# Two transformer blocks in one launch: input squares ahead of the modulation, tile pairs as the modulation units come, bias steps behind them

**Trace summary.** The page is one execution under the profiler, slowest core; times in us unless marked ns, Lnnn a source line. Parts: engine busy times, 40 slices in busy tenths (PEclk is TensorE's granted clock), DMA queues, the critical chain, the costliest instruction groups (busy, mean ns, idle before and its releaser), DMA issues.

```text
span 2404.9 us, 37105 instructions
## 1 busy us (share of the span) xinstructions
PE 2273.7 (95%) x15890; PEld 2118.0 (88%) x15890; DVE 1617.3 (67%) x2050; ACT 1183.0 (49%) x1403; POOL 0.2 (0%) x4
## 2 busy tenths in 40 slices
PE   6999899999899899999998999899899999998997
PEld 5787788888798789999888999799789999998997
DVE  7987799999695457546556664695458445656764
ACT  1534477777453344534754444353344535845442
POOL 0000000000000000000000000000000000000000
PEclk8999899999999899999999999899899999999999
DMA  7454399999454234434334354354234444343552
GB/s 295 144 189 145 133 372 373 369 369 376 177 178 158 88 105 161 170 126 158 123 106 158 141 177 174 116 182 140 106 108 173 159 157 142 120 143 141 180 182 95
DMA packets 62325, 427.45 MB, mean 178 GB/s; under 512 B 7632, under 2 KB 9936, under 8 KB 11728
## 3 DMA queue, kind: packets, MB, share of 16 engines
q1 hardware_dynamic: 62160, 425.06, 48.6%
HBM read 423.99 MB, written 1.05 MB: 177 GB/s over the span
## 4 chain that ended last, share of the span: by engine, by line
PE 85%; DVE 9%; ACT 3%; issue 2%; DMA 0%; SPq 0%; ACTq 0%; DVEq 0%
PE banks L1790 59%; PE banks L1808 9%; PE quad L1808 5%; ACT area_y_rounded L653 2%; DVE area_y L2265 2%; PE single L1524 1%; DVE slot_rounded L982 1%; PE quad L461 1%; PE single L573 1%; PE quad L524 1%; PE quad L560 1%; PE quad L548 1%; PE quad L508 1%; DVE slot_rounded L2295 1%; PE quad L563 1%
## 5 line engine op out<-in xcount | busy, mean ns | idle before, releaser
L1790 PE MATMUL banks<-spare_rounded,slot_rounded 128*128 128x272 f32 (+1 forms) x2176 | 628.0, 289 | 0.0
L1790 PE MATMUL banks<-spare_rounded,area_y_rounded 128*128 128x272 f32 (+1 forms) x1504 | 443.9, 295 | 12.8 <-DVE hn_rounded L971 12.8
L1790 PE MATMUL banks<-area_x_rounded,slot_rounded 128*128 128x272 f32 (+1 forms) x1568 | 446.7, 285 | 0.0
L1790 PE MATMUL banks<-hn_rounded,area_y_rounded 128*128 128x272 f32 (+1 forms) x1504 | 436.2, 290 | 0.0
L1790 PEld LDWEIGHTS banks<-spare_rounded,slot_rounded 128*128 128x128 f32 x2176 | 417.2, 192 | 0.0
L982 DVE TENSOR_TENSOR slot_rounded<-slot,area_y_rounded 128x2048 fp32r<-128x2048 f32 x118 | 269.8, 2290 | 211.0 <-ACT area_y_rounded L653 210.5
L1790 PEld LDWEIGHTS banks<-spare_rounded,area_y_rounded 128*128 128x128 f32 x1504 | 290.6, 193 | 16.8 <-DVE hn_rounded L971 13.6
L1790 PEld LDWEIGHTS banks<-area_x_rounded,slot_rounded 128*128 128x128 f32 x1568 | 296.4, 189 | 0.0
L1790 PEld LDWEIGHTS banks<-hn_rounded,area_y_rounded 128*128 128x128 f32 x1504 | 290.4, 193 | 0.1
L653 ACT ACTIVATE area_y_rounded<-slot 128x2048 fp32r<-128x2048 f32 x118 | 223.9, 1906 | 48.4 <-PE banks L1790 48.4
L982 DVE TENSOR_TENSOR slot_rounded<-slot,area_x_rounded 128x2048 fp32r<-128x2048 f32 x52 | 119.0, 2292 | 93.1 <-ACT area_x_rounded L653 93.0
(11 more groups left out here) (545 smaller groups left out, 5239.8 us busy)
## 6 DMA issues: line engine op xcount, KB each, us to landing
slot<-in_units_second SPq DMA_DIRECT2D x236, 1024.0 KB, 4.8
slot<-in_units_moe SPq DMA_DIRECT2D x100, 1024.0 KB, 4.9
slot<-in_units_first SPq DMA_DIRECT2D x32, 1024.0 KB, 4.9
spare<-in_units_moe SPq DMA_DIRECT2D x20, 1024.0 KB, 5.0
spare<-in_units_first SPq DMA_DIRECT2D x6, 1024.0 KB, 5.1
slot<-in_units_second SPq DMA_DIRECT2D x8, 768.0 KB, 4.2
slot<-in_units_first SPq DMA_DIRECT2D x2, 576.0 KB, 3.7
h<-in_x SPq DMA_DIRECT2D x1, 1024.0 KB, 8.3
```

The source lines that it names most:

```text
L1790: ins = nc.tensor.matmul(out, weights[w], x[a], start=start and i == 0, stop=stop and i == 2, **kw)
```

**Starting point.**

- time, median of 3: 2410.71 us
- profiled execution, time: 2406.68 us
- its span: 2404.9 us
- granted TensorE clock, mean: 0.971
- busy PE, DVE, ACT: 2273.7, 1617.3, 1183.0 us
- chain that ended last: PE 85%, DVE 9%, ACT 3%, issue 2%

**Reference program.**

```python
mod = jnp.einsum('bd,de->be', jax.nn.silu(c), w_ada[l]) + b_ada[l]
sh1, sc1, g1, sh2, sc2, g2 = [m[:, None, :] for m in jnp.split(mod, 6, axis=-1)]
h = _rms(x, norm1_g[l]) * (1.0 + sc1) + sh1
proj = h @ w_in[l]
c_q, c_kv, k_pe, dq, dk, dv = jnp.split(proj, IN_SPLITS, axis=-1)
...
# in _diff_attn, for each block of queries
bucket = _rel_bucket(positions[:, None, :] - qpos[:, :, None])
bias = jnp.moveaxis(rel_bias[bucket], -1, 1).astype(jnp.float32)
s = jnp.where(key_chunk[None, :] <= qc[:, None], s + bias[:, :, None], -jnp.inf)
```

**Change tried.** x is loaded ahead of the first unit, with a semaphore of its own, and TensorE sums its squares ahead of all modulation units. The frequencies move from the early constants to the first parameters, so the angles wait for no constants. The differences of bucket values come from 3 instructions in place of 30, the first bias step writes the table by itself, and the mask `chunks` is added in one instruction later. Ahead of the pairs stand 2 bias steps in place of 8, and behind pair 0 and pair 1 one each; of the other four, two are put ahead of `read_ada(8)` and two into the attention loop. `weights_low(0)` is moved from ahead of pair 2 to behind its `h1`, `weights_low(1)` and ScalarE's `weights_high` between and behind the pairs. The late loads follow the twelfth unit in place of the sixth.

```diff
@@ first_sync
+    (x_to, x_of), (const_to, const_of) = m.early_loads
+    sp.dma_start(x_to, x_of).then_inc(m.loaded_x.sem, 16)
     load(0)
-    for to, of in m.early_loads:
-        sp.dma_start(to, of).then_inc(m.loaded_early.sem, 16)
+    sp.dma_start(const_to, const_of).then_inc(m.loaded_early.sem, 16)
     for u in range(1, SLOTS):
         load(u)
-    for to, of in m.late_loads:
-        sp.dma_start(to, of).then_inc(m.loaded_late.sem, 16)
     for u in range(SLOTS, len(first.units)):
         load(u)
+        if u == first.w_in[3]:
+            for to, of in m.late_loads:
+                sp.dma_start(to, of).then_inc(m.loaded_late.sem, 16)
@@ first_tensor
-    for n, u in enumerate(ADA_EARLY):
+    pe.wait_ge(s.x_squared.sem, 1)
+    for k in range(KT):
+        ins = nc.tensor.matmul(m.quad[:, 1536:1536 + SEQ], m.ones[:, :], m.sq1[:, k, :], start=(k == 0), stop=(k == KT - 1))
+    tick(ins, s.x_stat)
+    for u in ADA_EARLY:
         ada_rows(u)
-        if n == 1:
-            pe.wait_ge(s.x_squared.sem, 1)
...
@@ first_scalar
-    act.wait_ge(m.loaded_early.sem, 16 * 2)
+    act.wait_ge(m.loaded_x.sem, 16)
     tick(f(m.sq1, m.x, ACT.Square), s.x_squared)
...
-    weights_high(0)
     for pair in range(KT // 2):
...
         tick(f(m.h1_high[:, both, :], m.h1[:, both, :], ACT.Copy), s.h1_high)
-    weights_high(1)
-    weights_high(2)
+        for n in ((), (0,), (1,), (2,))[pair]:
+            weights_high(n)
@@ first_vector
-    for b in range(2):
-        tick(ts(m.angle[:, b, :], m.inv_freq, m.pos[:, b:b + 1], None, ALU.mult), s.dve1_step)
+        tick(ts(m.angle[:, b, :], p1("inv_freq", 0, MLA_ROPE // 2), m.pos[:, b:b + 1], None, ALU.mult), s.dve1_step)
...
-    for i, (_, bucket) in enumerate(BUCKET_STARTS):
-        tick(tt(m.steps[:, 4 * i:4 * i + 4], p1("rel_bias", 4 * bucket, 4), p1("rel_bias", 4 * before, 4), ALU.subtract), s.dve1_step)
...
+    reach(steps.pop(0))
+    for h in range(DIFF_HEADS):
+        tick(ts(m.bias[:, h, :], m.reached[:, 0, :], step(0, h), p1("rel_bias", 4 * 15 + h), ALU.mult, ALU.add), s.dve1_step)
+    settle()
+    bias_steps(1)
+    v.wait_ge(m.loaded_early.sem, 16)
+    settle()
+    tick(tt(m.bias, m.bias, m.chunks.unsqueeze(1).to_broadcast([128, DIFF_HEADS, SCORES]), ALU.add), s.dve1_step)
...
-    bias_steps(4)
...
     link(tt(m.h1, m.x, m.root1.unsqueeze(1).to_broadcast([128, KT, SEQ]), ALU.mult))
-    bias_steps(4)
     for pair in range(KT // 2):
-        if pair == 2:
-            weights_low(0)
...
+        if pair < 2:
+            bias_steps(1)
+        elif pair == 2:
+            weights_low(0)
         v.wait_ge(s.h1_high.sem, pair + 1)
         tick(tt(m.h1_low[:, both, :], m.h1[:, both, :], m.h1_high[:, both, :].bitcast(F32), ALU.subtract), s.h1_low)
+        if pair == 3:
+            weights_low(1)
...
-    weights_low(1)
     weights_low(2)
...
-    bias_steps(1)
+    bias_steps(3)
     read_ada(8)
...
         if i < 7:
-            bias_steps(1)
+            bias_steps(2 if i in (2, 5) else 1)
             settle()
```

More of the change, by code:

```diff
@@ L190 @@
     PAR += _n
-CONST_FIELDS = [("inv_freq", 16), ("chunks", 384), ("first_of", 4), ("ident", 128), ("later", 128), ("causal", PACKED), ("strict", PACKED),
+CONST_FIELDS = [("chunks", 384), ("first_of", 4), ("ident", 128), ("later", 128), ("causal", PACKED), ("strict", PACKED),
                 ("lag", PACKED), ("cos", T), ("sin", T)]
-CONST_EARLY = 16 + 384 + 4 + 128
+CONST_EARLY = 384 + 4 + 128
 CONST_AT, CONST = {}, 0
@@ L1370 @@
                ("dq_g", 1), ("dk_g", 1), ("lambdas", 4), ("subln", 1), ("rel_bias", BUCKETS * DIFF_HEADS),
-               ("b_router", ROUTER), ("w_router", KT * ROUTER), ("c", KT), ("q_rope", MLA_ROPE), ("k_rope", MLA_ROPE)]
+               ("b_router", ROUTER), ("w_router", KT * ROUTER), ("c", KT), ("q_rope", MLA_ROPE), ("k_rope", MLA_ROPE), ("inv_freq", MLA_ROPE // 2)]
 PAR1_AT, PAR1 = {}, 0
@@ L1536, in first_tensor @@
     pe.wait_ge(s.silu_c_ready.sem, 1)
-    for n, u in enumerate(ADA_EARLY):
-        ada_rows(u)
-        if n == 1:
-            pe.wait_ge(s.x_squared.sem, 1)
-            for k in range(KT):
-                ins = nc.tensor.matmul(m.quad[:, 1536:1536 + SEQ], m.ones[:, :], m.sq1[:, k, :], start=(k == 0), stop=(k == KT - 1))
-            tick(ins, s.x_stat)
+    pe.wait_ge(s.x_squared.sem, 1)
[3 more added lines that the diff above has]
+    for u in ADA_EARLY:
+        ada_rows(u)
     def low_ready(unit):
@@ L2226, in first_vector @@
     link(copy(m.pos[:, :], m.pos_int[:, :]))
[L2227 to L2231, removed]
+    for q, (a, n) in enumerate(((0, 128), (128, 256))):
+        tick(ts(m.rel[:, a:a + n], m.pos[:, 2:2 + n], m.pos[:, q:q + 1], None, ALU.subtract), s.dve1_step)
+    for at, of, before, n in ((0, 0, 1, 15), (15, 17, 0, 1), (16, 18, 17, 14)):
+        tick(tt(m.steps[:, 4 * at:4 * (at + n)], p1("rel_bias", 4 * of, 4 * n), p1("rel_bias", 4 * before, 4 * n), ALU.subtract), s.dve1_step)
     for b in range(2):
-        tick(ts(m.angle[:, b, :], m.inv_freq, m.pos[:, b:b + 1], None, ALU.mult), s.dve1_step)
+        tick(ts(m.angle[:, b, :], p1("inv_freq", 0, MLA_ROPE // 2), m.pos[:, b:b + 1], None, ALU.mult), s.dve1_step)
     settle()
@@ L2245, in first_vector, with step, reach @@
     tick(ts(m.angle2, m.angle2, limit, -limit, ALU.min, ALU.max), s.angles_ready)
-    for q, (a, n) in enumerate(((0, 128), (128, 256))):
-        tick(ts(m.rel[:, a:a + n], m.pos[:, 2:2 + n], m.pos[:, q:q + 1], None, ALU.subtract), s.dve1_step)
-    before = 15
-    for i, (_, bucket) in enumerate(BUCKET_STARTS):
-        tick(tt(m.steps[:, 4 * i:4 * i + 4], p1("rel_bias", 4 * bucket, 4), p1("rel_bias", 4 * before, 4), ALU.subtract), s.dve1_step)
[L2253 to L2256, removed]
+    def step(i, h):
+        bucket = BUCKET_STARTS[i][1]
+        at = 4 * (bucket if bucket < 15 else bucket - 2) + h
+        return m.steps[:, at:at + 1]
     steps = list(range(len(BUCKET_STARTS)))
+    def reach(i):
+        link(ts(m.reached[:, i % 2, :], m.rel, float(BUCKET_STARTS[i][0]), None, ALU.is_ge))
     def bias_steps(n):
         for i in [steps.pop(0) for _ in range(n)]:
-            start = BUCKET_STARTS[i][0]
-            link(ts(m.reached[:, i % 2, :], m.rel, float(start), None, ALU.is_ge))
+            reach(i)
             for h in range(DIFF_HEADS):
-                tick(stt(m.bias[:, h, :], m.reached[:, i % 2, :], m.steps[:, 4 * i + h:4 * i + h + 1], m.bias[:, h, :], ALU.mult, ALU.add), s.dve1_step)
+                tick(stt(m.bias[:, h, :], m.reached[:, i % 2, :], step(i, h), m.bias[:, h, :], ALU.mult, ALU.add), s.dve1_step)
+    reach(steps.pop(0))
[6 more added lines that the diff above has]
+    tick(tt(m.bias, m.bias, m.chunks.unsqueeze(1).to_broadcast([128, DIFF_HEADS, SCORES]), ALU.add), s.dve1_step)
+    tick(copy(m.acs_parts, m.zeros[0:48, 0:T]), s.dve1_step)
+    tick(copy(m.pick, m.ident[0:48, 0:16]), s.dve1_step)
+    settle()
+    tick(copy(m.pick[32:48, :], m.ident[32:48, 32:48]), s.dve1_step)
     v.wait_ge(s.lambda_exps.sem, 1)
@@ L2668, in program @@
         m = Memory()
-        (m.inv_freq, m.chunks, m.first_of, m.ident, m.later, m.causal, m.strict, m.lag, m.cos, m.sin) = (
+        (m.chunks, m.first_of, m.ident, m.later, m.causal, m.strict, m.lag, m.cos, m.sin) = (
             const_sb[:, CONST_AT[name][0]:CONST_AT[name][1]] for name, _ in CONST_FIELDS)
@@ L2912, in program @@
         m.gather_read = gather_read
-        m.loaded, m.loaded_early, m.loaded_late, stored = Signal(sem("loaded")), Signal(sem("loaded_early")), Signal(sem("loaded_late")), sem("stored")
+        m.loaded_x, m.loaded, m.loaded_early, m.loaded_late, stored = Signal(sem("loaded_x")), Signal(sem("loaded")), Signal(sem("loaded_early")), Signal(sem("loaded_late")), sem("stored")
         m.early_loads = ((m.x, x), (const_sb[:, 0:CONST_EARLY], const[:, 0:CONST_EARLY]))
@@ L2995, in constants @@
     c["cos"], c["sin"] = np.cos(angle), np.sin(angle)
-    freq = np.float32(ROPE_BASE) ** (-np.arange(MLA_ROPE // 2, dtype=np.float32) / np.float32(MLA_ROPE // 2))
-    c["inv_freq"] = np.tile(freq[None, :], (128, 1))
     c["chunks"] = np.concatenate([np.where(np.arange(n)[None, :] // 64 <= (q + k[:, None]) // 64, 0.0, MASKED)
@@ L3076, in first_parameters @@
 def first_parameters(i):
+    freq = np.float32(ROPE_BASE) ** (-np.arange(MLA_ROPE // 2, dtype=np.float32) / np.float32(MLA_ROPE // 2))
     row = lambda a: np.tile(a.reshape(1, -1), (128, 1))
@@ L3087, in first_parameters @@
          "w_router": np.concatenate([i["w_rg"][0], i["w_re"][0]], axis=1).reshape(KT, 128, ROUTER).transpose(1, 0, 2).reshape(128, -1),
-         "c": columns_of(i["c"][0])}
+         "c": columns_of(i["c"][0]), "inv_freq": row(freq)}
     return packed(PAR1_FIELDS, PAR1_AT, PAR1, v)
```

**After the run.** The kernel needs nearly the same time, 0.31% less.

The changed kernel takes 2402.26 us (median of 6 runs, 2399.76 to 2407.38) against 2410.86 us (median of 6, 2406.78 to 2413.88): 8.6 us less, ratio 0.9969, interval 0.9955 to 0.9984. The forecast was 2398 us with a range of 2392 to 2405.

The account below looks back on a forecast made before the run. Waits decide the first 60 us, with VectorE, then TensorE, back to back afterwards. A start 16 us earlier, less 3.2 us for displaced bias steps, gives 12.8 us gained: 2398 us, range 2392 to 2405.

Parts of the forecast that it names:

- the head: First 60 us: eight early units end about 43 us, VectorE's second low weight tile begins about 47, 16 us earlier.
- TensorE's gap: 12.56 us idle after the early modulation units; products of the first three pairs, about 4.2 us, would close it.
- two steps ahead of the first late modulation read: Two displaced bias steps, 5.1 us, meet 4.33 us of VectorE idle time there: 0.8 us lost.
- the price of a step in the attention loop: Two displaced bias steps there, each 2.5 us against 1.34 us of idle time: 1.2 us lost each.
- strongest case for a slower kernel: Sum of squares holds TensorE at start, loop loses four steps, VectorE late: 5 us net, 2416 us; slower 0.02.

**Why the prediction was right on the direction and too high on the gain.**

**The main cause.** The kernel became 8.6 us faster (2410.86 to 2402.26 us) because VectorE gets through the head of the first block 15.2 us sooner, so that TensorE no longer stands idle for 12.56 us there (its longest wait between 44 and 82 us now is 0.5 us). It became no more than 8.6 us faster because two of the steps that build the bias table and were moved out of the head now stand in the attention loop, where they cost 6 to 7 us: with these two left out the changed kernel took 2395.43 us, 6.8 us less, and with two such steps added to the kernel before it took 2417.4 us against 2411.3, 6.1 us more.

**Right: the head.** The prediction followed VectorE and TensorE through the first 60 us, and had the last of the eight early modulation units at 43 us (measured 43.9), the second low part of a weight tile, which VectorE made from 63.11 us on, at 47 us (47.95), and so a start 16 us earlier (15.16). The squares of x start at 8.50 us instead of 7.7, which is most of the difference. The products of the first three pairs of feature tiles closed TensorE's gap as said.

**Which part brought it wasn't said, and isn't what the description of the change suggests.** Of the 15.16 us by which that low part starts earlier:

- 4.66 us are the displaced bias steps: with all steps put back where they were it started at 52.61 us.
- 6.55 us are VectorE's wait for the early constants, 6.82 us in the kernel before (the row below): with the steps back in front and that wait put back too it started at 59.16 us, and the time rose by 7.0 us, from 2399.73 to 2406.73.
- The other 3.95 us (63.11 - 59.16) are what is left. Rows that fit it: the bucket differences take 0.41 us in 3 instructions, against 2.27 us in 30 (the rows of L2252 and L2230 below, VectorE before and after), and 1.11 us of waiting for ScalarE ahead of that tile are gone. They weren't tried apart, and neither were the early sum of squares with the steps in front, the new places of the weight tiles and the later place of the late loads.

```profile
11.26 0.29 DVE L2228 CAST acs_parts_rounded<-mt 48x272 fp32r<-48x272 f32 x1 [6.82 <-DMA const_sb<-in_const]
...
14.81 2.27 DVE L2252 TENSOR_TENSOR work<-cpad 128x4 f32<-128x4 f32 x30
```

```profile
5.13 0.41 DVE L2230 TENSOR_TENSOR work<-cpad 128x60 f32<-128x60 f32 x3
```

The shares depend on the order in which parts are taken away. With the displaced steps in place, putting the wait for the constants back costs 0.37 us there, and loading and summing x behind the first units 0.66 us, since the eight units on TensorE, to 43.9 us, then are the floor.

**Right by luck: two steps ahead of the first late modulation read.** Two displaced steps stand ahead of the place where VectorE first reads modulation values that TensorE makes late. The prediction charged 0.8 us for them, 5.1 us of work less 4.33 us that VectorE idled there. VectorE still waited 0.56 us, so in this trace they cost nothing, but only since TensorE was later itself: 48 of its matmuls from 82.60 us on took 7.42 us where they took 5.88 before, at a granted clock of 0.89 over 80 to 95 us, behind a wait for VectorE that is as long in both kernels (2.5 and 2.7 us). That is what brought the lead from 15.16 to 13.89 us. The change doesn't bring this fall of the clock: the kernel before with two steps added much later on has it as well (7.17 us behind a wait of 2.72 us), and the changed kernel with x loaded behind the first unit hasn't. There VectorE didn't wait ahead of the read, and the lead fell by 0.35 us, from 14.50 to 14.15.

**Wrong: the price of a step in the attention loop.** The prediction charged 1.2 us for each of two, 2.5 us less the 1.34 us that VectorE idles ahead of a late modulation read. For the step behind item 2 of the loop that holds: 1.1 us. For the one behind item 5 it took the wrong slack. That step stands ahead of the scores and the normalisation that TensorE's transposes wait for, and TensorE waited for VectorE there already (0.61 us before, 3.12 us after), so the step counted in full, 2.51 us. The idle time that VectorE has further on, waiting for TensorE, can't pay for it. The Trainium skill says on the page "TensorE: Matmul & The Clock Gate" (section "Architectural detail: the array is 16× 32×32, not 1× 128×128") that VectorE's and ScalarE's queues are strict FIFO; the trace agrees, as VectorE's second step (168.06 us) and its normalisation (171.94 us), which the transposes of 172.55 us waited for, follow in program order.

**Missing: the clock behind the longer wait.** The prediction put nothing down for it. Behind that wait of 3.12 us, TensorE's granted clock was at the lower of its two levels, 1.2 GHz instead of 2.4 (0.50 from 172 to 180 us; the mean was 0.66 over 170 to 185 us, where the kernel before has 1.00). The next transposes took 0.90 us instead of 0.55 and the next modulation unit 6.41 instead of 3.72. That is 4.45 us more (lead 10.32 to 5.87 us), the largest single loss. It isn't chance: all four traces with a wait of 3.12 or 3.13 us there show it (units of 6.41, 6.41, 5.14 and 5.14 us), one of them the kernel before with two steps added; in the four with 0.61 or 0.62 us the unit takes 3.72 us. The same page of the Trainium skill says in its section "HAM oscillation — how this bites in real kernels" that a wait for data between groups of matmuls can throttle the clock again, so that the next group starts cold; the traces agree, with 6.41 us for a unit of 3.72 us behind the wait of 3.12 us.

The sum as measured in the traces, up to the end of the loop: 15.2 us gained, 1.3 lost to the clock at 82 us, 1.1 and 2.5 to the steps, 4.4 to the clock behind them, 5.9 us left. The times show 8.6 us, and the sum doesn't close better than that. Part of it is that falls of the clock vary from run to run: the 1.3 us aren't the change's, as said, and behind item 5 the clock took 4.45 us here and 3.2 us in the changed kernel with the wait for the constants put back. Of the six runs the fastest (2399.76 us) has a mean clock of 0.972, the slowest (2407.38 us) 0.969. The prediction's strongest case for a slower kernel, 5 us lost net with VectorE late in any case, didn't come about, as VectorE wasn't late in the head.

**What to carry to other kernels.**

Work moved out of a phase isn't free where its engine idles later: look at the first instruction behind the new place that another engine waits for, and whether it already waits there. Here two steps of 2.5 us cost 0 to 0.35 us ahead of a read that VectorE waits for itself, one cost 1.1 us behind item 2 of the attention loop, and one 2.5 us behind item 5, where it also brought a fall of TensorE's clock for up to 4.5 us more. Look for waits for data that isn't needed yet before moving work: the early constants held VectorE up for 6.8 us, and with that wait gone, the bias steps could have stayed in front, with no time lost that the runs can show (2399.73 us against 2402.26). Before two single traces are compared, look whether their clocks fall at the same places: here such falls moved the lead by 1.3 and 1.6 us without the change having a part in it.

**What was unexpected of the hardware.**

- A wait of 3.12 us on TensorE, in a stretch that is otherwise busy, was followed by half clock in four traces of four, and a wait of 0.61 us at the same place in none of four. Waits of 2.2 to 2.7 us ahead of the products between 82 and 98 us were followed by it in four traces of eight, and a wait of 2.7 us at the same instruction of the same work once with it and once without.
- Price of such a fall behind the wait of 3.12 us: 1.6 to 4.5 us, so more than the wait that brought it in the worst case.
- From 280 to 305 us, behind a long stretch at half clock in every trace, seven of eight traces have a mean clock of 0.87 to 0.93 and one 1.00: one trace's span can mislead by some microseconds about a change this small.
